# Two transformer blocks on one core: where the modulation work stands, and Silu ahead of a copy

## The edit

What is computed stays the same; what moves is the place of some of the work.

- `HALVES`: the 16 halves of gate and the 8 of branch go away. Proj gets one in each chunk from 4 on (before: from 12 on), and down 26 to 41 gets two a chunk (before: one). `MOD_BLOCKS` is reordered so that the "two" blocks stay in up and early down.
- `SUMS_AFTER`: a block's transposes stand two chunks behind its last half (before: three in proj, four in gate). In proj they come behind chunks 13, 21, 29, and behind gate 1. In gate they stand ahead of the probabilities' transposes; PE, ACT and the bank's order follow.
- ACT in up, j = 7: Silu (with its wait for DVE's side taps) stands ahead of the copy of Q1.
- The forms of the branch operand (`ext_ab`) lie in one tile each, three of them on the buffers `wm` and `acc`; so POOL loads nothing between proj's halves and the end of branch. `branch` moves to another place of `mem`.
- POOL: a second pair of loads stands ahead of the first `head_bias`, 28 loads behind it, none in gate, 17 behind the end of branch, and 22 and 26 in down.

```diff
-MOD_BLOCKS = ([(b, False) for b in (16, 17, 18, 19, 14, 15, 8, 9)] + [(b, True) for b in range(8)]
-              + [(b, False) for b in (10, 11, 12, 13, 20, 21, 22, 23)])
+MOD_BLOCKS = ([(b, False) for b in (16, 17, 18, 19, 14, 15)] + [(b, True) for b in range(8)]
+              + [(b, False) for b in (8, 9, 10, 11, 12, 13, 20, 21, 22, 23)])
 HALVES = {}
-for _k in range(12, 36):
-    HALVES[N0["proj"] + _k] = 1
-for _k in range(8):
-    HALVES[N0["gate"] + 4 * _k + 1] = HALVES[N0["gate"] + 4 * _k + 2] = 1
-for _k in range(1, 16, 2):
-    HALVES[N0["branch"] + _k] = 1
+for _k in range(32):
+    HALVES[N0["proj"] + 4 + _k] = 1
...
-for _k in [*range(1, 5), *range(7, 15), *range(17, 25), *range(26, 42)]:
+for _k in [*range(1, 5), *range(7, 15), *range(17, 25)]:
     HALVES[N0["down"] + _k] = 1
+for _k in range(26, 42):
+    HALVES[N0["down"] + _k] = 2
...
-            _late = 4 if N0["gate"] <= _n < N0["branch"] else 3 if _n < N0["wout"] else 2
-            if _b + 1 < len(MOD_BLOCKS) and MOD_BLOCKS[_b + 1][1]:
-                _late = 1
+            _late = 1 if _b + 1 < len(MOD_BLOCKS) and MOD_BLOCKS[_b + 1][1] else 2
...
-        ext_ab = [(cut(3072 + 512 * n, 2, 2, P), cut(6144 + 512 * n, 2, P)) for n in range(4)]
+        ext_ab = [cut(26880, 2, 3, P), cut(27648, 2, 3, P), cut(28416, 2, 3, P), cut(3072, 2, 3, P)]
...
                     chunk(n, G0["gate"] + u, c, 4, of_x)
+                    mod_sums(n)
                     if c == 1:
                         pe.wait_ge(s["probs_ready"], u + 1)
-                        pe.wait_ge(s["bank7_free"], THROUGH7[n])
+                        if u == 0:
+                            pe.wait_ge(s["bank7_free"], bank7_turn("sum", 3, 0) + 1)
...
                     if j == 7:
-                        first_keep(G0["up"] + 2 * i + 1)
                         act.wait_ge(s["bank7_free"], bank7_turn("up_gate", i, 1) + 1)
                         h4 = hidden[:, 4 * i:4 * i + 4, :]
                         act.activation(h4, h4, ACT.Silu).then_inc(s["up_g_act"], 1)
+                        first_keep(G0["up"] + 2 * i + 1)
...
+            mod_loads(2)
             head_bias(0)
-            mod_loads(24)
+            mod_loads(28)
             for u in range(8):
                 if u < 7:
                     head_bias(u + 1)
-                mod_loads(2)
                 if u % 2:
                     pool.wait_ge(s["attn_kept"], u + 1)
...
-            mod_loads(23)
+            pool.wait_ge(s["weight_used"], 2 * N0["wout"])
+            mod_loads(17)
...
-            mod_loads(16)
+            mod_loads(22)
             norm_rstd("ctx")
-            mod_loads(16)
+            mod_loads(26)
```

More of the change, by code:

```diff
@@ L251, in build @@
         mix_tmp, mix_junk = cut(18432, 4, 2, T), cut(20480, D)
-        branch = [cut(8192 + 1024 * n, 2, CN) for n in range(2)]
+        branch = [cut(4096 + 1024 * n, 2, CN) for n in range(2)]
         merged_t = cut(17664, KD, T)
@@ L622, in of @@
                 def of(j, pair):
[L623 removed]
+                    even, odd, ext = oab[:, m, 2 * pair, :], oab[:, m, 2 * pair + 1, :], ext_ab[pair][:, m]
                     return {Q1: even[:, 0:P], Q2: odd[:, 0:P], Q4: odd[:, P:T], Q7: even[:, P:T],
[L625 removed]
+                            Q5: ext[:, 0, :], Q6: ext[:, 1, :], Q3: ext[:, 2, :]}[j]
                 return of
@@ L1627, in _ @@
                 op.then_inc(s["exps_done"], 1)
+                for c in range(2):
+                    mod_keep(N0["gate"] + 4 * u + c)
                 act.wait_ge(s["probs_turned"], u + 1)
@@ L1921, in combine @@
             def combine(even, odd, ext, done):
-                one, two, three = ext
-                pool.tensor_tensor(one, even[:, :, P:T], odd[:, :, P:T], SUB)
+                pool.tensor_tensor(ext[:, :, 0], even[:, :, P:T], odd[:, :, P:T], SUB)
                 pool.tensor_tensor(even[:, :, P:T], even[:, :, 0:P], even[:, :, P:T], SUB)
                 pool.drain()
-                pool.tensor_tensor(two, one, even[:, :, 0:P], SUB)
+                pool.tensor_tensor(ext[:, :, 1], ext[:, :, 0], even[:, :, 0:P], SUB)
                 pool.drain()
-                pool.tensor_tensor(three, odd[:, :, 0:P], two, ADD).then_inc(s[done], 1)
+                pool.tensor_tensor(ext[:, :, 2], odd[:, :, 0:P], ext[:, :, 1], ADD).then_inc(s[done], 1)
             taken_halves = [0]
```

19 lines of the change are left out of this document (4 added, 15 removed).

## The program it belongs to

```
proj = rmsnorm(x) @ w_in                                    # "proj": 9 groups of columns, then "gate": 8
merged = sigmoid(ga) * (out_a @ w_branch_a) + sigmoid(gb) * (out_b @ w_branch_b)      # "branch"
x = x + merged @ w_out                                      # "wout"
u = conv over tokens of (rmsnorm(x) @ w_up)                 # "up": gate half and value half
x = x + (silu(gate) * val) @ w_down                         # "down"
mod_x = split(silu(c) @ w_mod + b_mod, 6)                   # 2048 x 12288, one row
mod_c = split(silu(c_ctx) @ w_mod + b_mod, 6)               # only shift and scale of the first norm are used
hc, hx = rmsnorm(ctx or x) * (1 + scale) + shift            # "ctx", "mix", then "wout2", "up2", "down2"
```

## The kernel as it stood

| | us |
|---|---|
| median of 3 runs (2944.24 to 2945.42) | 2945.1 |
| the profiled execution's own time | 2944.24 |
| its span | 2942.4 |
| PE busy (97% of the span) | 2858.7 |
| DVE busy (67%) | 1957.8 |
| ACT, POOL busy | 413.7, 346.8 |
| moved by DMA | 569.47 MB, mean 194 GB/s |

### Profiler output for the unedited kernel

One profiled execution on the slowest core, in us unless ns is written; L12 is line 12 of the kernel. 1 busy time (PEld: TensorE's weight loads), 2 busy tenths in 40 slices (PEclk: granted clock), 3 DMA queues, 4 the chain that ended last, 5 costly groups with the idle time before them and its releaser, 6 DMA issues.

```text
span 2942.4 us, 34314 instructions
## 1 busy us (share of the span) xinstructions
PE 2858.7 (97%) x13116; PEld 2405.0 (82%) x13116; DVE 1957.8 (67%) x3074; ACT 413.7 (14%) x899; POOL 346.8 (12%) x428
## 2 busy tenths in 40 slices
PE   6999999998999999999999999999799999999998
PEld 5888888887888888888884467778688888888887
DVE  4887777987988898888761003348676666555454
ACT  2221112011111111110012122331200000000000
POOL 1011221010112121210110001111011111010000
PEclk9999999999999999999999999999999999999999
DMA  7677666676666666677773444437576676555553
GB/s 229 184 254 233 191 193 195 213 247 191 210 206 201 207 207 207 207 245 243 251 235 110 135 135 137 124 120 225 162 222 214 212 213 207 171 171 164 173 176 123
DMA packets 269765, 569.47 MB, mean 194 GB/s; under 512 B 20330, under 2 KB 21240, under 8 KB 269088
## 3 DMA queue, kind: packets, MB, share of 16 engines
q1 hardware_dynamic: 235728, 456.19, 50.1%
q0 software_dynamic: 30416, 108.87, 12.0%
q10 hardware_dynamic: 3456, 2.21, 0.3%
HBM read 563.28 MB, written 3.92 MB: 193 GB/s over the span
## 4 chain that ended last, share of the span: by engine, by line
PE 69%; issue 17%; DVE 6%; DVEq 3%; DMA 2%; ACT 1%; ACTq 0%; POOL 0%; POOLq 0%
PE PS L512 53%; PE PS L695 7%; PE PS L705 4%; DVEq L942 1%; DVE mem L1035 1%; DVE sums L943 1%; DVE sums L940 1%; DVE sums L945 1%; PE PS L562 1%; DMA mem<-in_w_mod 1%; DVE ring L941 1%; PE PS L842 1%; PE PS L530 0%; PE PS L715 0%; PE PS L554 0%
## 5 line engine op out<-in xcount | busy, mean ns | idle before, releaser
L512 PE MATMUL PS<-sums,mem 128*128 128x256 f32 x3584 | 1066.9, 379 | 0.0
L512 PE MATMUL PS<-ring,mem 128*128 128x256 f32 x3152 | 893.6, 379 | 0.0
L512 PE MATMUL PS<-ring,act_t 128*128 128x256 f32 x2928 | 794.2, 380 | 3.6 <-DVE mem L978 2.4
L512 PEld LDWEIGHTS PS<-sums,mem 128*128 128x128 f32 x3584 | 681.7, 190 | 93.0
L512 PEld LDWEIGHTS PS<-ring,mem 128*128 128x128 f32 x3152 | 596.1, 190 | 79.5
L512 PEld LDWEIGHTS PS<-ring,act_t 128*128 128x128 f32 x2928 | 548.9, 191 | 75.2 <-DVE mem L978 3.3
L940 DVE TENSOR_TENSOR sums<-ring 128x512 f32<-128x512 f32 x380 | 277.5, 730 | 394.0 <-PE PS L512 363.6
L1035 DVE SCALAR_TENSOR_TENSOR mem<-mem,small 128x512 f32<-128x512 f32 x480 | 353.0, 756 | 36.8 <-DMA mem<-in_w_mod 7.4
L1940 POOL DMA_DIRECT2D mem<-in_w_mod x192 | 139.3, 726 | 1599.7 <-DVE mem L1035 1481.4
L943 DVE TENSOR_TENSOR sums<-sums,ring 128x512 f32<-128x512 f32 x380 | 276.7, 728 | 29.5 <-issue 1.3
L945 DVE TENSOR_TENSOR sums<-sums,ring 128x512 f32<-128x512 f32 x380 | 270.8, 713 | 30.0 <-issue 2.2
(11 more groups left out here) (242 smaller groups left out, 1631.8 us busy)
## 6 DMA issues: line engine op xcount, KB each, us to landing
ring<-in_w_in SPq DMA_DIRECT2D x240, 512.0 KB, 3.7
mem<-in_w_mod POOLq DMA_DIRECT2D x192, 512.0 KB, 4.9
ring<-in_w_up SPq DMA_DIRECT2D x176, 512.0 KB, 3.8
ring<-in_w_ffn_in SPq DMA_DIRECT2D x176, 512.0 KB, 3.7
ring<-in_w_down SPq DMA_DIRECT2D x88, 512.0 KB, 4.3
ring<-in_w_ffn_out SPq DMA_DIRECT2D x88, 512.0 KB, 3.8
ring<-in_w_out SPq DMA_DIRECT2D x64, 512.0 KB, 4.5
ring<-in_w_branch_a SPq DMA_DIRECT2D x16, 512.0 KB, 3.6
```

Of the source, the lines that this page charges most:

```text
L512: mm = pe.matmul(product(g, j), of(j, 2 * (c if part is None else part) + q), weights(j, n, q), start=lead and j in OPENS, stop=tail, skip ...
```

## Forecast, written ahead of the run

TensorE was taken to bound the kernel almost everywhere. 7.7 + 1.3 + 1.4 + 17.8 + 10.3 = 38.5 us on the profiled 2944.2 gave 2983 us; own range 2975 to 2989, whole range 2965 to 2998.

## Measured

Run time went up by 1.6%.

| | before | after |
|---|---|---|
| median of the runs, us | 2945.26 (2944.24 to 2945.57, 4 runs) | 2990.53 (2987.43 to 2995.87, 4 runs) |
| ratio | | 1.0156, interval 1.0139 to 1.0174 |
| profiled execution, its own time | 2944.24 | 2992.15 |
| span | 2942.4 | 2990.3 |

The changed kernel is slower by 1.56%, about 45 us. The forecast was 2983, range 2965 to 2998. The time lies in the range, 7.5 us beyond the forecast itself and outside the 2975 to 2989 that the forecast gave itself. Between the two profiled executions the span grew by 47.9 us, and the trace says where. I read it by the start of each chunk, after less before, and took the step of that difference in each stage.

A forecast was written before the change was run, and what follows sets the result against it.

The forecast's parts named there:

- The term of down: Down 26 to 41: two halves a chunk outrun two load buffers at 7.6 us a pair; PE waits 10.3 us.
- Proj, 7.7 + 1.3 us: Proj: eight more halves delay the rotation's sum (4.5 us) and ACT's copy (3.2 us), plus 1.3 us for the clock.
- The one fall added for the clock: Proj: one more fall of the granted clock behind the new waits, 1.3 us, bounds 0 and 2.7.
- Gate, 1.4: Gate: PE waits 1.4 us while ACT empties the sum transposes' bank; halves leaving gate and branch gain 0.
- Silu ahead of the copy, 17.8: Up: PE waits eleven times for the copy of Q1 now behind Silu; 17.8 us, bounds 14.5 and 19.
- The rival in which DVE comes earlier: Up: Silu's move costs nothing because DVE arrives earlier once PE was held; 2965 us, chance 0.08.
- DVE's own work fits: Down 26 to 41: DVE's sums and two halves take 5.9 of the chunk's 6.04 us.
- 18 us for a pair every 8.2 us: Down: if a pair's load cycle is 8.2 us, PE waits 18 us instead of 10.3.
- Loads that keep up: Down: pairs come every 6.04 us, so the 10 us wait vanishes; 2972 us, chance 0.20.
- Not slower: Whole kernel: DVE's relief in gate and branch is worth what the rest costs; 2942 to 2945 us, chance 0.03.
- The clock in the waits of up: Up: clock falls at six waits, 1.3 us each, +8, 2991 us; chance 0.21 together with slower loads.
- the rival of the clock or slower loads: Clock falls in up's waits or an 8.2 us load cycle in down; 2991 us, both together 2999, chance 0.21.

The follow-up runs named there:

- the third buffer: Changed kernel plus a third w_mod load buffer for the halves of down 26 to 41; 2977.15 us, ratio 1.0100 to the kernel before.
- the swap alone: Kernel before with one edit: in up, ACT's Silu stands ahead of the copy of Q1; 2963.15 us, ratio 1.0053.
- The second measurement of the changed kernel: Changed kernel unaltered, run again beside one with the context's 1/rms moved on POOL; 2996.59 us, ratio 1.0160 to the kernel before.
- the moved transposes: Kernel before with the first group's head transposes one chunk later and POOL's drain ahead of its wait for the squares; 2943.74 us, ratio 0.9990.
- without the swap: Changed kernel with the copy of Q1 put back ahead of Silu in up; 2976.80 us, ratio 1.0101 to the kernel before.

## Review

### Why the prediction was right, and where it was not

The range held, and three of the four terms came near their size. The term of down was too small by 7 us, and that the other differences (0.7 in proj, 0.2 in gate, 2.5 behind down, -1.1 in small steps) add up to only about 2 is in part luck, as they carry what the clock did in two executions.

**Proj, 7.7 + 1.3 us: 9.7.** Its three links are all in the trace: waits for the rotation's last sum, then for the copy behind chunk 13. The second L1092 was put at an end of 117.3; it ended at 117.74 + 1.23 = 119.0. DVE has no wait there that it hadn't before. From the first L1087 (87.80) to the second it is 29.94 us, where it was 22.21, so four halves made 7.7 us: 1.65 each instead of 1.5, and 1.1 for one L936 that took 1.76 us instead of 0.69. The copy's wait was 3.2 in the forecast, 3.3 where the clock didn't fall ahead of it, 1.7 where it did. The one fall added for the clock came in this execution, but the row that priced it was one execution's: the same wait of 2.76 us stands in two other profiles at a granted clock of 1.00, so its agreement is luck.

**Gate, 1.4: 1.6**, with the wait of 1.4 us in its place. The gain from the 24 halves that left was put at 0 and was 0 in all runs: no stage got shorter by it.

**Silu ahead of the copy, 17.8: 17.8 in the changed kernel, 17.3 alone.** The even steps cost 2.0 to 2.3 us (the first 1.5), the odd ones 0.9 to 1.3, as worked out from the 0.71 us wait and the transposes in the odd i. The rival in which DVE comes earlier is refuted by both runs.

**Down, 10.3: 17.3.** This is the step that failed, in its size. The mechanism held: two buffers, reload after use, sums in order behind the halves, a wait for w_mod in nearly every chunk, and PE's first wait for the sums at chunk 34 (forecast near 35). Three numbers were too small, and one piece of work was left out. The cycle of a pair was taken as 7.6 us from the earlier trace rows; without its first and its gather step it was (114.1 - 6.6 - 11.1)/12 = 8.0. The pair was taken to run back to back, 3.2 us; in steady state its second half waits as well (1.55 us in the rows above), as the load that it needs was issued only after the second half of the pair before. And PE needed not the sums alone but the norm's piece L980 behind them, 0.6 us from the end of the sums to PE's start, which the forecast never named. Together (114.1 - 108.8) + 1.4 (from the start of the pair to its sums it is 4.6 and not 3.2) + 0.6, less 0.3 as DVE began that much earlier than assumed: the 7.0 us that were missing. L980 also stands behind every pair from chunk 34 on, 0.7 us each, so that DVE's own work there was 6.6 us a chunk, as the third buffer showed, and not 5.9 of 6.04; "DVE's own work fits" was wrong there, though with two buffers the loads set the cycle. Whether the drain of the context's norm is a part of the longer cycle is open (0 to 2 us). The forecast gave 18 us for a pair every 8.2 us; by its own sum 8.0 makes 16, and the other two numbers the rest. The two pairs in the earlier trace rows each stood behind a chunk with a single half; here sixteen stand in a row.

**Behind down, 0: 2.5.** Not a step of the prediction. In this execution the clock was down longer in mix and ahead of wout2. All ten other profiles show 0.9 to 4.1 us there, also those with nothing changed near it; only the profiled execution of the kernel before has none. It is the spread between executions, not the change.

**The rivals.** Loads that keep up: refuted, with the cause shown by the third buffer. Not slower: refuted by 45 us; nothing came back from gate and branch. The clock in the waits of up: none of its falls in the first profiled execution of the changed kernel and none with the swap alone, but two in each of the three other profiles with the swap, 1.8 us each. So the forecast was wrong to price it at 0 and the rival to price it at 1.3 us for each of six waits: it comes for none to two of the eleven, in some executions and not in others, and it can come behind 0.8 us, where the forecast counted none. The second measurement of the changed kernel is 48.9 us above the kernel before, the first 45.3; in its profile two such falls make 3.5 us. The median fell where the rival of the clock or slower loads stood, 2991, by its second half: a load cycle of 8 us.

### What to carry to other kernels

While the transfer engines have room, the time from one use of a load buffer to the next is set by a chain (use, issue, landing, use), which the mean bandwidth doesn't tell: ask for it at the spacing that the change creates, not at that of the isolated case in the profile, and count everything that is queued behind the last wait. One buffer more took away 16 us with the same loads. An in-order engine whose next instruction waits for a slow partner must not have a short copy behind it that TensorE needs; that held for Silu in up and again for the moved transposes. Work taken off an engine that nobody waits for gave nothing in any run. And one profile is one draw of the clock: before a step of 1 to 2 us is put down to an edit, look at it in profiles in which that stretch is unchanged.

### What the runs showed of the hardware

- A drain on POOL took 2.03 and 1.70 us where POOL had issued DMAs since the last one, even 10 and 25 us after the last issue, and 4.6 to 6.5 us right behind an issue. One more drain while POOL was waiting anyway brought the first two down to 0.15. So it isn't a slow first instruction after a rest: the addition still came first after 10 and 25 us of it.
- The granted clock answers a short wait in some executions and not in others: behind 0.8 us and behind 2.76 us (both above), and behind the same wait of 3.0 us for the rotation, 0.79 in the window from 118 to 126 us of the changed kernel and 1.00 in that of the same without the swap, whose instructions up to there are the same. Even the wait of 3.3 us for the bank's copy, here without the swap and then with the third buffer, again the same up to there:

```profile
134.00:140.00 6.00, 5.53 (x15) 4.62 (x16) 5.57 (x9) 1.63 (x9) 0.71 (x1) 0.50 0.32 103
...
134.00:140.00 6.00, 5.89 (x29) 5.26 (x30) 5.63 (x9) 1.27 (x9) 0.71 (x1) 1.00 0.45 120
```

The page "TensorE: Matmul & The Clock Gate" of the Trainium skill, Part 1, has the clock follow how busy the engine has lately been; the runs agree in that these falls stand behind waits, and that it isn't the wait's length alone. The price of one was 1.3 to 3.4 us.
- At a long wait of PE the loss by the clock differs between executions of unchanged code. Around the norm of wout2's end the granted clock over 35 us was 0.80 in the kernel before and 0.71 in the run with the swap alone, whose second chunk behind it starts 1.8 us later for it.
